# Reordering one block's instructions on three engines and a DMA queue of a fused decoder layer

## The edit

Within block 1, two squares go from between exponentials and conv_out to the block's front, a third goes behind A's first gate, and the scalings and the sample's conv_in_s change places on VectorE. In blocks 1 and 2 the third turned softmax tile follows bg's projection. In all blocks but 2, the copy of the fourth turned tile stands between the taps of conv A and its gate. In block 0 the loads of two x tiles stand ahead of u's copies, and at the start each x tile is copied by itself.

```diff
--- before.py
+++ after.py
@@ -719,11 +719,8 @@
                 project(b, "za", 0)
                 if ge is not None:
                     weighted_s(ge)
-                if b in (1, 2):
-                    turn_p(b, 2)
                 project(b, "bg", 0)
-                if b in (0, 3):
-                    turn_p(b, 2)
+                turn_p(b, 2)
                 ln_stats(b)
                 if ge is not None:
                     heads_s(ge)
@@ -974,6 +971,9 @@
                         cast_w(4 + j)
                 if b == 0:
                     square_x("s", 0, 0)
+                if b == 1:
+                    for k in nxt[:2]:
+                        square_x(*k)
                 if b != 1:
                     copy_q(b, 0)
                     copy_q(b, 1)
@@ -1010,9 +1010,6 @@
                     exps_s(ge)
                 for t in range(3):
                     exps(b, t)
-                    if b == 1 and t == 0:
-                        for k in nxt[:2]:
-                            square_x(*k)
                     conv_out(b, t)
                     if t == 1:
                         if b == 0:
@@ -1020,9 +1017,9 @@
                             copy_q(1, 1)
                         copy_cg(b, 0)
                 exps(b, 3)
+                gate_a(b, 0)
                 if b == 1:
                     square_x(*nxt[2])
-                gate_a(b, 0)
                 copy_cg(b, 1)
                 if b == 1:
                     square_x(*nxt[3])
@@ -1178,6 +1175,8 @@
                     on.wait_ge(v_self, n)
                     n = step(dve.scalar_tensor_tensor(out=acc[:], in0=bv[:, k:k + 512], scalar=cst[:, C_WCA + 3 * j + k:C_WCA + 3 * j + k + 1],
                                                       in1=acc[:], op0=ALU.mult, op1=ALU.add))
+                if j == 0 and b != 2:
+                    turned_p(b, 3)
                 if j != 1:
                     gate_a_out(b, j)
                 on.wait_ge(v_self, n)
@@ -1329,11 +1328,14 @@
             dve.memset(cvh[:], 0.0)
             on.wait_ge(d_idf, 16)
             dve.tensor_copy(out=idb[:], in_=idf[:]).then_inc(v_idb, 1)
-            for t in (0, 2):
-                scale_x("p", 0, t)
-                scale_x("p", 0, t + 1)
-                copy_h("p", 0, t)
-                copy_h("p", 0, t + 1)
+            scale_x("p", 0, 0)
+            copy_h("p", 0, 0)
+            scale_x("p", 0, 1)
+            scale_x("p", 0, 2)
+            copy_h("p", 0, 1)
+            scale_x("p", 0, 3)
+            copy_h("p", 0, 2)
+            copy_h("p", 0, 3)
             cast_w(6)
             for b in range(4):
                 ge, gl = EARLY.get(b), LATE.get(b)
@@ -1398,11 +1400,12 @@
                 score_max(b, 1)
                 if ge is not None:
                     norm_p_s(ge)
+                if b == 1:
+                    scale_x(*nxt[0])
                 norm_p(b, 0)
+                if b == 1:
+                    scale_x(*nxt[1])
                 y_bf16(b, 0)
-                if b == 1:
-                    for k in nxt[:2]:
-                        scale_x(*k)
                 score_max(b, 2)
                 turned_p(b, 0)
                 norm_p(b, 1)
@@ -1425,7 +1428,8 @@
                 if b:
                     on.wait_ge(*full("lnm", b - 1))
                 ln_var(lnt, v_lnvar, bank_of("lnst", b)[:, 0:8].rearrange("p (t w) -> p t w", w=2))
-                turned_p(b, 3)
+                if b == 2:
+                    turned_p(b, 3)
                 if ge is not None:
                     attn_out_s(ge)
                 if b == 1:
@@ -1434,15 +1438,17 @@
                 ln_nb(lnt, v_lnnb)
                 if b == 1:
                     copy_h(*nxt[1])
-                    conv_in_s()
-                    scale_x(*nxt[3])
                 for jx in range(2):
                     attn_out(b, jx)
                 conv_a_in(b, 1)
                 gate_a_out(b, 1)
                 if gl is not None:
                     score_max_s(gl)
+                if b == 1:
+                    scale_x(*nxt[3])
                 ln_elem(b)
+                if b == 1:
+                    conv_in_s()
                 conv_a(b, 1)
                 if b == 1:
                     copy_h(*nxt[2])
@@ -1700,10 +1706,10 @@
                     load_res(b, t)
                     if b == 0 and t == 1:
                         sp.dma_start(out=gfin[:], in_=g_final.partition_broadcast(128)).then_inc(d_gfin, 16)
+                for k in NEXT[b + 1][:2] if b < 3 else []:
+                    load_x(*k)
                 if b == 0:
                     u_in(sp, on, 1)
-                for k in NEXT[b + 1][:2] if b < 3 else []:
-                    load_x(*k)
                 if b == SB:
                     for j in range(3):
                         u_out(sp, on, S, j)
```

## The computation

```python
h = rmsnorm(x, g_norm)
bg_a, cg_a, v_a, z_a, a_b, g_b, z_b, q_x, z_x = split(h @ w_in)
conv_a, new_ctx_a = causal_dwconv(ctx_a, cg_a * v_a, w_conv_a, b_conv_a)   # 3 taps
out_a = bg_a * conv_a * jax.nn.silu(z_a)
u_b = a_b * jax.nn.sigmoid(g_b)
conv_b, new_ctx_b = causal_dwconv(ctx_b, u_b, w_conv_b, b_conv_b)          # 31 taps
out_b = jax.nn.silu(layernorm(conv_b, ln_g, ln_b)) * jax.nn.silu(z_b)
out_x = cross_attn(q, mk, mv) * jax.nn.silu(z_x)                           # 4 heads, 256 memory tokens
mixed = jnp.concatenate([out_a, out_b, out_x], axis=-1)
y = rmsnorm(x + mixed @ w_out, g_final)
```

## Baseline

| what | value |
|---|---|
| time, median of 3 runs | 346.37 us (346.36 to 348.95) |
| profiled execution, its own time | 346.85 us |
| span of its slowest core / of all cores | 345.3 us / 342.1 to 345.3 us |
| TensorE matmul busy | 318.6 us (92%) |
| VectorE busy | 239.7 us (69%) |
| ScalarE busy | 163.5 us (47%) |
| GpSimd busy | 57.9 us (17%) |
| VectorE busy from 150 to 190 us | 35.64 of 40 us |
| mean granted TensorE clock of that core | 0.994 |

### Profiler output for the unedited kernel

How to read it: one execution, slowest core, us unless ns; L and a number is a source line. 1 busy time by engine, 2 the same in 40 slices (tenths; PEclk the granted TensorE clock), 3 DMA queues, 4 the chain that set the end, 5 groups by cost and what they waited for, 6 DMA issues and landing times.

```text
span 345.3 us, 7374 instructions; the slowest of 8 cores (342.1 to 345.3 us)
## 1 busy us (share of the span) xinstructions
PE 318.6 (92%) x2418; PEld 163.9 (47%) x2454; DVE 239.7 (69%) x469; ACT 163.5 (47%) x355; POOL 57.9 (17%) x112
## 2 busy tenths in 40 slices
PE   7799989999899997879999999989999999999991
PEld 2454485545444444534844544444444444455440
DVE  0646489458896757789988726787887505879984
ACT  3664472496042379436243164961713238922152
POOL 2363131300100213020043121011002300010022
PEclk9999999999999999999999999999999999999997
DMA  6999999999969935989044999994000697930024
GB/s 165 310 325 335 278 303 228 157 200 149 149 110 271 244 104 59 272 249 324 3 68 96 267 135 237 268 272 100 2 1 16 115 225 173 260 134 2 0 121 182
DMA packets 27620, 59.64 MB, mean 173 GB/s; under 512 B 3280, under 2 KB 13648, under 8 KB 27568
## 3 DMA queue, kind: packets, MB, share of 16 engines
q1 hardware_dynamic: 21312, 47.38, 47.2%
q0 software_dynamic: 5264, 10.84, 20.7%
q10 hardware_dynamic: 1008, 0.96, 1.0%
HBM read 57.30 MB, written 12.32 MB: 202 GB/s over the span
## 4 chain that ended last, share of the span: by engine, by line
PE 66%; DMA 10%; DVE 8%; issue 7%; ACT 3%; POOL 2%; SPq 1%; DVEq 0%; POOLq 0%; ACTq 0%
PE pb L447 36%; PE pb L533 16%; DMA stg<-w_in 7%; PE pb L457 5%; DMA yq<-xp 4%; PE pb L559 2%; PE pb L477 2%; PE pb L468 1%; PE pb L434 1%; DVE p L1133 1%; DVE stg L1146 1%; DVE xh L1075 1%; SPq L1631 1%; PE pb L488 1%; PE pb L510 1%
## 5 line engine op out<-in xcount | busy, mean ns | idle before, releaser
L447 PE MATMUL pb<-hT,win 128*128 128x512 bf16 (+1 forms) x805 | 177.1, 371 | 4.4 <-issue 1.4
L447 PEld LDWEIGHTS pb<-hT,win 128*128 128x128 bf16 x832 | 78.3, 98 | 90.4 <-issue 9.9
L533 PE MATMUL pb<-wout,u 128*128 128x512 bf16 x186 | 41.7, 379 | 0.6 <-issue 0.4
L890 ACT ACTIVATE yq<-stg 128x1024 bf16<-128x1024 f32 x15 | 15.9, 1057 | 37.0 <-DVE stg L1237 36.9
L859 ACT ACTIVATE p<-pb,nmx 128x256 bf16<-128x256 f32 x64 | 29.8, 503 | 2.9 <-DVE nmx L1124 2.9
L533 PEld LDWEIGHTS pb<-wout,u 128*128 128x128 bf16 x192 | 18.7, 98 | 22.2 <-issue 0.3
L1124 DVE TENSOR_REDUCE nmx<-pb 128x2 f32<-128x512 f32 x32 | 20.6, 684 | 7.7 <-PE pb L468 7.7
L1237 DVE TENSOR_TENSOR stg<-stg,pb 128x512 f32<-128x512 f32 x30 | 19.8, 684 | 8.2 <-PE pb L533 8.2
L457 PE MATMUL pb<-u,w 128*32 128x512 bf16 x384 | 22.9, 380 | 1.0 <-ACT yq L874 1.0
L1229 DVE SCALAR_TENSOR_TENSOR stg<-stg,rs,gfin 128x1024 f32<-128x1024 f32 x15 | 19.2, 1283 | 5.9 <-POOL rs L1502 5.5
L1075 DVE TENSOR_SCALAR xh<-xpr,rsn 128x1024 bf16<-128x1024 f32 x13 | 9.7, 756 | 16.0 <-POOL rsn L1502 16.0
(11 more groups left out here) (177 smaller groups left out, 431.0 us busy)
## 6 DMA issues: line engine op xcount, KB each, us to landing
stg<-xp SPq DMA_DIRECT2D x16, 512.0 KB, 7.9
yp<-stg SPq DMA_DIRECT2D x15, 512.0 KB, 8.8
stg<-w_in SPq DMA_DIRECT2D x13, 512.0 KB, 11.0
xpr<-xp SPq DMA_DIRECT2D x12, 512.0 KB, 9.8
u<-ud SPq DMA_DIRECT2D x27, 135.0 KB, 6.7
stg<-w_mem SPq DMA_DIRECT2D x4, 512.0 KB, 17.3
win<-w_in POOLq DMA_DIRECT2D x2, 1024.0 KB, 21.1
wout<-w_out POOLq DMA_DIRECT2D x1, 2048.0 KB, 35.5
```

Of the source, the lines that this page charges most:

```text
L447: i = pe.matmul(p[:, cols], lhsT=win[:, c, k, :], rhs=hT[b % 2][:, k, cols], start=(k == 0), stop=(k == 7))
L533: i = pe.matmul(banks[t, half][:], lhsT=o[:, k, t * 128:(t + 1) * 128], rhs=wout[:, k, half * 512:(half + 1) * 512], start=(k == 0), stop= ...
L890: act.activation(out=yq[2], in_=x_res((b, t))[0], func=AF.Square, accum_out=ss2[:, n % 4:n % 4 + 1]).then_inc(c_sq2, 1)
```

## Measured

Run time stayed within half a per cent, down by 0.49%.

The changed kernel takes 344.92 us (median of 19 runs, 343.58 to 347.54) against 346.75 us for the kernel before, run beside it (346.07 to 348.95). The ratio is 0.9951, with a 95% interval from 0.9933 to 0.9969: it is half a per cent, 1.8 us, faster. The forecast was 5.0 us.

The account below looks back on a forecast made before the run. The prediction took TensorE to bound the kernel; gains of at most 5.3 + 1.1 + 1.2 = 7.6 us, about a third taken back, left 5 us. Predicted 341.4 us, range 338.5 to 346.2.

Parts of the forecast that it names:

- TensorE bounds this kernel: Whole kernel: TensorE is busy for 92% of the span, so the change gains what it takes out of TensorE's gaps.
- frees weighted (1.0): Block 1: copying the last turned tile after the taps removes TensorE's 1.0 us wait ahead of the multiplication by V.
- Block 1's waits at 5.3 us: Between 116 and 160 us, TensorE waits of 1.8 + 1.5 + 1.0 + 1.0 = 5.3 us would end.
- VectorE, 89% busy ..., takes back about a third: Second half of block 1: VectorE and new small waits take back about a third of 7.6 us, leaving 5 us.
- The v bank: Block 1: conv_in_s and the last scaling leave this bank's way, ending a TensorE wait of 1.5 us.
- TensorE's wait of 1.1 us for the turned tile in block 0: Block 0: copying the last turned tile after the taps ends a TensorE wait of 1.09 us.
- 1.2 us ahead of the third tile's turn in block 2: Block 2: the third tile's turn, now following bg's projection, hides a TensorE wait of 1.17 us behind that projection.
- The start gives nothing: Start of the kernel: it stays fixed by arriving weights and tiles, so no gain there.
- the strongest counter-case: Front squares delay gates and bank releases by 2.1 us, x tiles delay u's copies; the kernel ends near 349 us.
- 1.8 had been forecast: Block 1: with the squares at the front beside projections, the first conv_out comes some 1.8 us sooner.
- The feared waits for u's copies: Counter-case: x tiles loaded first delay u's copies, and TensorE stands for them; no separate size given.

## Looking back

### Why the prediction was wrong

The direction was right and the time lay inside the range, which reached from a gain of 0.2 us to one of 7.9 us and so says little; of 5.0 us forecast 1.8 came. The step that failed is the first one: "TensorE bounds this kernel ..., so the change gains what it takes out of TensorE's gaps". The main cause is that in the second half of block 1 and from block 3's LayerNorm to the end VectorE sets the pace of the changed kernel, so TensorE's waits could be removed without gaining their length; and the copy of the last turned softmax tile, moved ahead of the LayerNorm, made VectorE itself later, by 1.0 us in block 1 and 0.6 us in block 3. With that copy put back in blocks 1 and 3 the kernel took 343.54 us instead of 344.92, and the two stretches became 1.7 us shorter; that is about half of the 3.2 us that were missing.

- **The copy of the last turned tile, made earlier, "frees weighted (1.0)"**, the multiplication by V. This step had the wrong sign in blocks 1 and 3. Before, VectorE made this copy while GpSimd computed the LayerNorm's rsqrt. Moved ahead, it left VectorE standing 1.33 instead of 0.35 us in block 1 and 1.54 instead of 0.91 us in block 3. The move alone, made on the kernel before, gave 347.57 us against 346.56 (ratio 1.0027, interval 1.0001 to 1.0053), where the forecast's terms for it, 1.0 in block 1 and 1.1 in block 0, said 2.1 us less. Nor was the wait there to be had on most cores: ahead of weighted in block 1 seven of the eight cores waited 0.3 us or less in the kernel before, and the 1.0 us was the slowest core's alone.
- **Block 1's waits at 5.3 us.** The sum was read from the slowest core, whose third x tile came 4.68 us late. On core 1, with 0.36 us for the same tile, TensorE's waits in that stretch were 1.9 + 1.0 + 0.5 = 3.4 us. Between its long convolution and its output projection the block took 47.5 us on the slowest core, 45.1 in the median of the cores and 44.8 on the quickest; afterwards it took 44.2 in the median and 44.1 on the quickest.
- **"VectorE, 89% busy ..., takes back about a third."** The right suspicion, much too small: of the 7.6 us added up, 2.6 were to be taken back, and 5.8 were. On core 1 TensorE was 3.0 us ahead of the kernel before at `weighted` and 1.3 us ahead at the output projection, which now waits 1.1 us for VectorE's gate product; before, TensorE had come there 0.2 us after that product's end. With the copy restored and one VectorE instruction of 0.75 us left out of the block, TensorE no longer waited for the product and the block was 0.7 us shorter. The third softmax tile's turn, put back ahead of bg's projection in block 1 on the kernel with the copy restored, brought back 1.4 us of TensorE wait there, took 1.1 us of it off three later waits, and cost 0.3 us of the block.
- **The v bank, a bank that VectorE frees behind the LayerNorm (1.5 us), said to come sooner because conv_in_s and a scaling left its way.** TensorE still waited for it, 1.2 us on all eight cores after 0.5 to 1.5 us before, since VectorE had lost 1.0 us at the LayerNorm. With the copy put back it was 0.2 us.
- **TensorE's wait of 1.1 us for the turned tile in block 0, and of 1.2 us ahead of the third tile's turn in block 2.** Right in kind: both waits went, and the stretches with them shortened by 0.8 and 0.7 us. In block 2 a new wait of 0.28 us ahead of `weighted` took some back.
- **The start gives nothing.** No gain was found; its scatter from run to run hides anything below a microsecond.
- **Block 3** had no term in the sum. It lost 0.6 us to the copy, and all of it reached the end. On core 1 VectorE was 2.1 us ahead of the kernel before when it took up the taps, 1.5 us ahead behind the rsqrt, and 1.5 us ahead at its last tile. From block 3's conv to the end it took 58.2 us before, 58.8 after, 58.2 with the copy put back.
- **The squares at the front and the x tiles loaded ahead of u's copies, which by the strongest counter-case would cost time.** The squares pushed nothing that TensorE waited for, and the first conv_out began 2.1 us earlier, counted from the block's first matmuls, where 1.8 had been forecast. With u's copies loaded first again the kernel took 350.14 us, since ScalarE then stood 2.5 to 6.0 us for the tiles; the loads' order by itself moved nothing (346.54 against 346.56 us). The feared waits for u's copies did occur: in block 1 of the changed kernel's profiled execution two cores stood 1.4 and 2.9 us for them. No run moved the squares alone, so what they are worth by themselves is not shown.

The Trainium skill says in "Perfetto Trace Analysis", section "Optimization Strategy", that kernels can have "multiple regimes, where the most-contended engine changes over time". The traces here agree: TensorE is the busiest engine over the span with 93%, and yet it waits 1.1 us for VectorE at the end of block 1.

The measured sum is then: block 0 to 1 -0.8, block 1 -0.9, the stretch with block 2 -0.7, block 3 +0.6, in all -1.8 us. Open stays why waits for u's copies were more frequent in the changed kernel's profiled execution (on six cores, against one before). Over the 19 runs of the changed kernel the slowest core lay 2.3 us above the mean of the cores, against 1.9 and 2.2 us in two sets of runs of the kernel before, so whether these waits made it later is not shown.

### What to carry to other kernels

Before moving an instruction ahead to free one engine, see what it was filling on its own: if the next thing in that engine's order waits for an answer from another engine, the instruction was free where it stood (here 0.61 us of VectorE, in blocks 1 and 3). Cut the span at fixed instructions on every core and compare the stretches; a sum of waits from the slowest core mixes the kernel's own waits with late transfers. A wait is worth its length only if the engine that it holds up is still the one that sets the pace at the stretch's end, so count the lead at the end of the stretch and not in its middle.

### What the runs showed of the hardware

The wait in block 1 grew by 0.98 us although the copy filled only 0.61 us. The other 0.4 us is GpSimd's first step, in the timeline of core 1 of the changed kernel:

```profile
145.32 0.59 POOL L1505 TENSOR_SCALAR lnt<-lnt 128x4 f32<-128x4 f32 x1 [4.07 <-DVE lnt L1194]
146.06 1.02 POOL L1508 TENSOR_TENSOR lnt<-lnt,nhalf 128x4 f32<-128x4 f32 x1
```

It took 0.59 us instead of the 0.19 to 0.20 us of the other blocks, and did so on all eight cores. VectorE's scaling of an x tile (a tensor_scalar from fp32 to bf16) ran from 145.11 to 145.86 us, and GpSimd's step ended at 145.91. Before, the copy out of PSUM ran beside that step, and it took 0.20 us. The Trainium skill states in "SBUF — State Buffer", section "Who interferes with whom", that such a VectorE instruction can take the port pair that it shares with GpSimd, and that the one that comes second waits until the other is done. This step agrees with it: it was 0.59 us on every core of the three kernels in which the scaling was already running, and 0.20 us on every core of the five in which the copy out of PSUM ran instead. The other order does not agree: in the kernel before, GpSimd's second step (1.02 us) began 0.04 us ahead of a scaling, and the scaling took its 0.74 us all the same. No run here isolates the port pair as the cause.
